# A floor of five microseconds on the planned length of stick-breaking attention steps

## The diff under test

Each of the 48 steps advances the plan by the pace of its pair times a factor of its width: 0.4375 for 128 keys, 0.625 for 256, 0.8125 for 384, 1 for 512. With paces of 8.7, 8.7, 6.4 and 5.4 us a step of the last pair had 2.36, 3.38, 4.39 or 5.4 us. Now no step has less than 5.0 us. That lengthens the 128-wide steps of all pairs and the 256-wide ones of the last two, and the 384-wide ones of the last. No instruction is added or taken away; what changes is the place of instructions in each engine's order.

```diff
         self.at = [start]
         for i, _, _, w in self.steps:
-            self.at.append(self.at[-1] + paces[i] * (0.25 + 0.75 * w / HALF))
+            self.at.append(self.at[-1] + max(5.0, paces[i] * (0.25 + 0.75 * w / HALF)))
         self.at += [self.at[-1] + (n + 1) * paces[-1] for n in range(5)]
```

## The program it belongs to

```python
proj = jnp.einsum('bsd,de->bse', rmsnorm(h, attn_norm_g[l]), w_in[l])
q_sb, k_sb, v_sb, c_q, c_kv, k_rope = jnp.split(proj, splits, axis=-1)
q_m = jnp.einsum('bsr,re->bse', rmsnorm(c_q, q_a_norm_g[l]), w_q_b[l])
kv  = jnp.einsum('bsr,re->bse', rmsnorm(c_kv, kv_a_norm_g[l]), w_kv_b[l])
...
def stick_breaking_block(q_blk, k_pre, v_pre, t0):       # per block of 128 queries
    z = jnp.einsum('bqhd,bkhd->bhqk', q_blk, k_pre).astype(jnp.float32) * SB_SCALE
    sp = jnp.where(strict, jax.nn.softplus(z), 0.0)
    excl = lax.cumsum(sp, axis=3, reverse=True) - sp
    a = jnp.where(strict, jnp.exp(jax.nn.log_sigmoid(z) - excl), 0.0)
    return jnp.einsum('bhqk,bkhd->bqhd', a.astype(v_pre.dtype), v_pre)
```

## Baseline

| | |
|---|---|
| time, median of 3 runs | 3002.01 us (2998.87 to 3002.78) |
| profiled execution's own time | 2994.4 us |
| its span | 2992.6 us |
| TensorE matmul (PE) busy | 2873.4 us, 96% |
| VectorE (DVE) busy | 1755.2 us, 59% |
| ScalarE (ACT) busy | 1204.2 us, 40% |
| GpSimd (POOL) busy | 646.0 us, 22% |

### Profiler output for the unedited kernel

How to read it: one execution, slowest core, us unless ns; L and a number is a source line. 1 busy time by engine, 2 the same in 40 slices (tenths; PEclk the granted TensorE clock), 3 DMA queues, 4 the chain that set the end, 5 groups by cost and what they waited for, 6 DMA issues and landing times. The chain is left out here.

```text
span 2992.6 us, 42690 instructions
## 1 busy us (share of the span) xinstructions
PE 2873.4 (96%) x16915; PEld 2307.5 (77%) x16915; DVE 1755.2 (59%) x2371; ACT 1204.2 (40%) x1845; POOL 646.0 (22%) x367
## 2 busy tenths in 40 slices
PE   8998898999999999999999999999999999999997
PEld 6776667788888888777677777778878788877885
DVE  4666867565544222665558777767566323358857
ACT  4444755343333112444643333323333333544433
POOL 2311013334443222430000000000000244431234
PEclk9999999999999999999999999999999999999998
DMA  5433200333336222343632122214333233456644
GB/s 174 150 112 103 68 22 12 118 138 113 113 113 231 89 93 91 134 176 107 128 100 65 59 68 68 74 42 150 112 110 100 97 113 110 163 217 225 247 150 135
DMA packets 166053, 350.57 MB, mean 117 GB/s; under 512 B 13920, under 2 KB 71520, under 8 KB 165600
## 3 DMA queue, kind: packets, MB, share of 16 engines
q1 hardware_dynamic: 138784, 283.08, 29.5%
q10 hardware_dynamic: 27072, 64.76, 5.6%
HBM read 242.93 MB, written 101.71 MB: 115 GB/s over the span
## 5 line engine op out<-in xcount | busy, mean ns | idle before, releaser
L2466 PE MATMUL psum<-normed_hi,w_hi 128*128 128x512 f32 x984 | 418.6, 425 | 3.9 <-PEq L185 3.4
L2468 PE MATMUL psum<-normed_hi,w_lo 128*128 128x512 f32 x984 | 385.6, 392 | 0.0
L2467 PE MATMUL psum<-normed_lo,w_hi 128*128 128x512 f32 x984 | 384.6, 391 | 0.0
L1607 POOL TENSOR_TENSOR w_lo<-raw,w_hi 128x1024 fp32r<-128x1024 f32 x79 | 195.4, 2474 | 618.0 <-ACT w_hi L1285 577.3
L3869 POOL TENSOR_TENSOR w_lo<-raw,w_hi 128x1024 fp32r<-128x1024 f32 x1 | 3.4, 3442 | 1044.9 <-ACT w_hi L2108 1044.9
L2466 PEld LDWEIGHTS psum<-normed_hi,w_hi 128*128 128x128 f32 x984 | 185.4, 188 | 51.0 <-issue 14.8
L2468 PEld LDWEIGHTS psum<-normed_hi,w_lo 128*128 128x128 f32 x984 | 184.9, 188 | 40.8
L2467 PEld LDWEIGHTS psum<-normed_lo,w_hi 128*128 128x128 f32 x984 | 185.8, 189 | 36.9 <-issue 6.5
L2108 ACT ACTIVATE buffer<-psum,par 128x512 f32<-128x512 f32 (+1 forms) x131 | 93.3, 713 | 286.8 <-PE psum L2468 272.7
L1285 ACT ACTIVATE w_hi<-raw 128x1024 fp32r<-128x1024 f32 x79 | 83.2, 1053 | 292.4 <-PE psum L1165 256.6
L1912 DVE TENSOR_TENSOR res<-psum,res 128x512 f32<-128x512 f32 x80 | 55.2, 690 | 210.5 <-PE psum L1165 210.5
(11 more groups left out here) (574 smaller groups left out, 7336.1 us busy)
## 6 DMA issues: line engine op xcount, KB each, us to landing
raw<-in_w_in SPq DMA_DIRECT2D x75, 512.0 KB, 4.4
scratch_in<-buffer ACTq DMA_DIRECT2D x51, 512.0 KB, 2.7
raw<-in_w_mlp SPq DMA_DIRECT2D x42, 512.0 KB, 3.5
scratch_gate<-gate_out ACTq DMA_DIRECT2D x60, 256.0 KB, 2.0
gate_in<-scratch_gate SPq DMA_DIRECT2D x27, 512.0 KB, 4.3
scratch_hid<-hidden_out ACTq DMA_DIRECT2D x44, 256.0 KB, 4.3
split_plain<-scratch_y SPq DMA_DIRECT2D x20, 512.0 KB, 7.9
raw<-in_w_br SPq DMA_DIRECT2D x18, 512.0 KB, 4.9
```

Source lines behind the costliest of these rows:

```text
L1607: pool.tensor_tensor(to[1].lo, to[0], to[1].hi.bitcast(F32), ALU.subtract).then_inc(w_lo, 1)
L2466: pe.matmul(out, hi, xh, start=k == 0, stop=False)
L2467: pe.matmul(out, hi, xl, start=False, stop=False)
L2468: mm = pe.matmul(out, lo, xh, start=False, stop=k == DC - 1)
```

## Timing with the edit

New time over old: 1.0019, so close to no change.

The kernel with the floor took 3007.47 us (median of 20 executions, 3002.94 to 3012.01) against 3000.92 us before (20 executions, 2995.98 to 3004.18): ratio 1.0019, 95% interval 1.0014 to 1.0025. It is slower by about 6 us.

The account below looks back on a forecast made before the run. The prediction took TensorE's idle time inside the stick-breaking stage as all that reordering could win. Its terms, -3 + 2.8 + 1, came to about +1 us, giving 3003 us, between 2996 and 3010.

Parts of the forecast that it names:

- Closer latent products wait more for ScalarE to empty their two banks: Latent products, packed into 11 step starts instead of 13, would wait longer for their banks: about 1 us lost.
- Two wide steps more at the end lose their filling: End of stick-breaking: VectorE's 4.8 us per wide step against TensorE's 3.4 us, unfilled in two more steps: about 2.8 us lost.
- Waits of turns between latent products shrink: Steps with latent products: waits of turns, such as the 1.56 us one, should shrink: about 3 us to win.
- While projection units stand between the steps there is none to win: Stick-breaking steps among projection units: TensorE is already full, 49.76 of 50 us busy, so no idle time to win.
- The low-rank norm: Rival: the norm, shifted among VectorE's steps, delays turns less; 6.51 us wait goes, 2995 us; faster by over 0.2% given 0.20.

## Afterwards

### Why the prediction was right, and where its sum was not

**Outcome.** The prediction said 3003 us, between 2996 and 3010, a loss of about 1 us, most likely within 0.2%. The kernel took 3007.47 us, ratio 1.0019 (1.0014 to 1.0025): slower, in the range, and at the edge of 0.2%. The direction was right, the size too small by some 5 us. The direction was in part luck: it hung on 0.8 us left over from three terms, of which only the smallest had both the mechanism and the sign that the runs show.

**Main cause.** The floor moves the latent products (the 28 small matrix products for the latent attention) into fewer steps, and TensorE loses time around them: it waits more, and its clock falls behind some of the waits. No work was added. With the full floor and the latent products planned 2.5 instead of 2.1 us apart, so that they reach as many steps as before, the ratio was 1.0004 (0.9995 to 1.0014) instead of 1.0019. What the waits are for was shown in a part of the change, the floor on the last of the four pairs of heads alone: there it is the two banks into which the latent products go, which ScalarE has still to empty. A second, smaller loss, among the projection units, is likely but not measured apart.

**Closer latent products wait more for ScalarE to empty their two banks, about 1 us.** The mechanism was right, the size was the failed term. With 5 us steps and products 2.1 us apart, three short ones can follow the scores of one step, and the third needs a bank whose copy stands in ScalarE's order behind two sigmoids of 1.02 us each, which themselves waited 1.12 us for VectorE's mask. The wait was 1.90 us, and TensorE's products ran at half clock behind it (0.78 instead of 0.40 us). With the floor on the last pair of heads alone, there were two such waits (1.64 and 1.86 us) and a loss of 5.7 us (ratio 1.0017, 1.0009 to 1.0026); with ScalarE's copies moved 0.8 us earlier in the plan there, and nothing else, the ratio was 1.0003 (0.9995 to 1.0012). In the full change the same move left 1.0012 (1.0001 to 1.0024). That would make these waits some 2 to 3.5 us of the 6, but the interval overlaps that of the full change, and in the trace without them the waits of the turns (the transposes of the attention's shares) had grown from 6.7 to 9.9 us. So how much of the full change's loss they are stays open.

**Two wide steps more at the end lose their filling, 2.8 us.** No run shows this cost in the time, and none excludes a part of it. With the floor on the last pair and earlier copies three wide steps run unfilled, one more than before, and the kernel is at 1.0003 (0.9995 to 1.0012). With the latent products of the old kernel packed 1.775 us apart, without any floor, TensorE waited as long at the end as with the full change (7.5 and 6.9 us, 4.1 us in the old kernel), and the ratio was 1.0003 (0.9993 to 1.0013). The traces of these two kernels do show the latent attention starting 3.5 and 3.7 us later, counted from the first stick-breaking scores, in executions 2.6 to 2.7 us slower than the kernels' medians. With the full change, the trace has low clock at the end, 0.51 from 385 to 390 us, behind a turn's wait of 2.03 us.

**Waits of turns between latent products shrink, 3 us to win.** They did not: waits of the turns that nothing in the profile explains sum to 6.7 us before (322 to 393 us) and 6.7 us after (324 to 400 us). By the program a turn needs the result of VectorE's chain of scans and multiplications, and the floor doesn't shorten that chain; that the waits are for it is argued, not shown.

**While projection units stand between the steps there is none to win.** True, but there was something to lose, and the sum had no term for it. TensorE's busy time between 64 and 275 us fell from 203.0 to 200.8 us. The transposes of the values share a bank with the turns, and waits of one for the copy of the other rose by 1.4 us; waits of the value transposes for VectorE rose by 1.0 us. With the floor on the first three pairs alone and the copies of the latent products earlier, the loss is 2.5 us by the medians, ratio 1.0011 (1.0002 to 1.0019).

**The low-rank norm,** the way in which the time was to end lower, stayed: the long wait there was 6.51 us before and 6.52 us after.

**The clock.** About half of the loss is clock rather than idle time, by the two traces: up to the latent scores TensorE's waits grew by 3.2 us, and low clock in the last stretch took about 3.4 us more (estimated from the granted clock; from 325 to 400 us it was 0.98 before and 0.93 after). Half of these 3.4 us lies behind the bank wait, the other half at the end. Over the whole span the mean granted clock was 0.9854 in 20 executions with the floor and 0.9867 in 35 of the kernel before; 0.0013 of 3005 us are 3.9 us, an upper estimate, as part of the low clock falls on TensorE's waits. With the floor on the last pair alone it was 0.9861, with earlier copies there 0.9871. The prediction had no term for it, though the rows it used showed a clock of 0.80 in the stretch with the most idle time. The Trainium skill, "TensorE: Matmul & The Clock Gate", section "What's actually happening", says that the clock follows how busy the engine has lately been; the stretches of the kernel before agree (1.00 where TensorE was busy for 49.76 of 50 us, 0.80 where it was for 22.96 of 35).

**Open.** The parts don't add up: the floor on the last pair alone and on the first three alone each lost 5 to 6 us, the whole 6. Each order makes bank waits at other products, so a part can be as bad as the whole. Why the spread products left 0.04% in the full change, and the earlier copies 0.12%, lies within the intervals and wasn't told apart; the waits among the projection units stand in the trace with the spread products too. An edit that takes away only the waits of the value transposes wasn't tried, nor one that fills only the end.

### What to carry to other kernels

Where a plan's times only sort instructions, a change of one lane's pace is a change of every neighbourhood: list which producer now stands how many places behind the consumer that frees its bank, on both engines' orders, before counting idle time that might be filled. A short product that follows two others within one step needs its bank's copy ahead of that step's long ScalarE work. A wait of 2 us can cost twice its length when the clock falls behind it (here 1.90 us of wait, then 5 us at a clock of 0.66, an estimated 1.7 us more), so a sum of waits alone comes out too small. An edit that takes a wait away from a trace has to be followed to where the waiting went, and its worth read from medians.

### What the runs showed of the hardware

Executions of one kernel differ by how much low clock they meet: over the 20 executions with the floor the span followed the granted clock (0.983 in the longest, of 3010.2 us, 0.987 in the shortest, of 3001.1 us). In the trace with the floor one wait of 1.90 us, after 1.0 clock and busy products, was followed by products at half speed. A wait of 1.96 us at 376.0 us in the same trace was followed by products at full speed (turns of four in 0.63 us), and one of 2.03 us at 384.7 us, by half speed again. In the eleven traces of this case TensorE has 27 waits of 1.5 us or more between 325 us and the first latent scores, all after full clock; the granted clock fell to 0.50 within 3 us behind 15 of them, and stayed at 1.00 behind 12. So a wait of this length makes low clock possible rather than certain, and single traces are to be read with the medians beside them.
